# Gate products over all eight gather chunks, merge rows split chunk by chunk, low parts in quarters

## What was changed

1. The gate's 56 steps behind unit 0 are spread as 7, 7, 7, 7, 7, 7, 6 and 3 over the chunks (`GB_FILL`); four stand behind the last logits and one between the last `p_turns` and the last `values`. ScalarE evacuates a unit where it now ends (`GB_END`).
2. The prompt rows of the attention output are split into high and low parts chunk by chunk, as soon as the gate's last unit has read that chunk of `AXh` (`gb_last`); ScalarE makes the high parts of the last three.
3. Both last `p_turns` and `values` stand before the AO products. The last `o_transposes` stand behind five of the eight steps of the first AO half.
4. The low part of a block of weights is made by four instructions of 128 x 256, everywhere in the kernel, and within the chunks behind the gathers of the values.
5. The values of chunk 7, quarters 0 and 1, are gathered into the keys' buffers, after the last turn of those.

```diff
@@ -71,6 +71,20 @@
 P1_SLOT, P1_SLOT_USE = (2, 3, 4, 5, 0, 1, 2, 4, 5), (0, 0, 0, 0, 0, 0, 1, 1, 1)
 ORDER = (4, 0, 1, 2, 3)
 
+
+
+GB_FILL = ((2, 2, 1, 2), (1, 2, 2, 2), (2, 2, 1, 2), (2, 1, 2, 2), (2, 2, 1, 2), (2, 2, 1, 2), (2, 1, 1, 2), (1, 1, 1, 0))
+GB_END = {(1, 0): 1, (2, 0): 2, (3, 1): 3, (4, 1): 4, (5, 2): 5, (6, 3): 6}
+
+
+def v_home(i, b4):
+
+    return 0 if i == 7 and b4 < 2 else 1
+
+
+def kv_sets(v, b4):
+
+    return 8 + (1 - 2 * v) * (b4 < 2)
 
 
 def first_row(l):
@@ -410,6 +424,7 @@
         ls_mm, ls_max, ls_exp = sem("ls_mm"), sem("ls_max"), sem("ls_exp")
         pt_t, pt_e, pv_mm, os_e, ot_t, ot_e = (sem("pt_t"), sem("pt_e"), sem("pv_mm"), sem("os_e"),
                                                sem("ot_t"), sem("ot_e"))
+        gb_last, o_high = sem("gb_last"), sem("o_high")
         o_acc = sem("o_acc")
         qst_done, lp_mm, lp_max = sem("qst_done"), sem("lp_mm"), sem("lp_max")
         lp_exp, lp_inv, pp_norm = sem("lp_exp"), sem("lp_inv"), sem("pp_norm")
@@ -518,8 +533,10 @@
         def _(pool):
             def rest(s, n, slot):
                 pool.wait_ge(hi_done[s], n + 1)
-                pool.tensor_tensor(WL[slot][:, :, :], ST[s][:, :, :], WH[slot][:, :, :].bitcast(F32),
-                                   ALU.subtract).then_inc(lo_done[s], 1)
+                for k in range(0, KC, 2):
+                    e = pool.tensor_tensor(WL[slot][:, k:k + 2, :], ST[s][:, k:k + 2, :], WH[slot][:, k:k + 2, :].bitcast(F32),
+                                           ALU.subtract)
+                e.then_inc(lo_done[s], 1)
 
             def p1_rest(l, j):
                 rest(j % 2, l * USES[j % 2] + j // 2, P1_SLOT[j])
@@ -564,10 +581,11 @@
 
                 def gather(v, i, b4):
 
-                    pool.indirect_dma_start(KVB[v][b4][:].rearrange("p t d -> p (t d)"), None, (rows_k, rows_v)[v],
+                    to = v_home(i, b4) if v else 0
+                    pool.indirect_dma_start(KVB[to][b4][:].rearrange("p t d -> p (t d)"), None, (rows_k, rows_v)[v],
                                             bass.IndirectOffsetOnAxis(ap=IDXH[:, i % 4, 4 * (i // 4) + b4:4 * (i // 4) + b4 + 1],
                                                                       axis=0)
-                                            ).then_inc(kv_in[v][b4], 16)
+                                            ).then_inc(kv_in[to][b4], 16)
 
                 def k_gather(i, b4):
 
@@ -581,8 +599,14 @@
                     if i > 0:
                         pool.wait_ge(pv_mm, l * CHUNKS + i)
                         apart(pool, started)
-                    for b4 in range(4):
+                    for b4 in range(0 if i < CHUNKS - 1 else 2, 4):
                         gather(1, i, b4)
+
+                def v_last(b4):
+
+                    pool.wait_ge(kt_t, l * 64 + 8 * (CHUNKS - 1) + 2 * b4 + 2)
+                    apart(pool, started)
+                    gather(1, CHUNKS - 1, b4)
 
                 gb_rest(0)
                 for s in range(2):
@@ -595,15 +619,18 @@
                 for i in range(CHUNKS - 1):
                     k_gather(i + 1, 0)
                     k_gather(i + 1, 1)
-                    if i < CHUNKS - 2:
-                        gb_rest(i + 2)
+                    if i == 0:
+                        gb_rest(2)
                     else:
-                        rest(0, l * USES[0] + phase_use(0, AO), 0)
-                    if i > 0:
                         v_gathers(i)
                     k_gather(i + 1, 2)
                     k_gather(i + 1, 3)
+                    if 0 < i < CHUNKS - 2:
+                        gb_rest(i + 2)
+                v_last(0)
+                v_last(1)
                 v_gathers(CHUNKS - 1)
+                rest(0, l * USES[0] + phase_use(0, AO), 0)
                 rest(1, l * USES[1] + phase_use(1, AO), 1)
                 with pool.Fori(0, 3) as i:
                     for s in range(2):
@@ -978,6 +1005,8 @@
                         mm = pair_products(PS[0], s, AXh, AXl, k, first_row(l), half(l))
                         if k == KC - 1:
                             mm.then_inc(mm_done[s], 1)
+                        elif u == KC - 1:
+                            mm.then_inc(gb_last, 1)
                         gb_k[0] += 1
 
                 pe.wait_ge(cso_ready, l + 1)
@@ -998,7 +1027,7 @@
 
                 def k_turns(i, b4):
 
-                    pe.wait_ge(kv_in[0][b4], (l * CHUNKS + i) * 16 + 16)
+                    pe.wait_ge(kv_in[0][b4], (l * kv_sets(0, b4) + i) * 16 + 16)
                     for n in range(KVH):
                         if i + b4 > 0:
                             pe.wait_ge(kt_e, l * 64 + 8 * i + 2 * b4 + n - 1)
@@ -1053,30 +1082,32 @@
                                       start=True, stop=False)
                     for j in range(4):
                         for b4 in range(4):
+                            home = v_home(i, b4)
                             if j == 0:
-                                pe.wait_ge(kv_in[1][b4], (l * CHUNKS + i) * 16 + 16)
+                                pe.wait_ge(kv_in[home][b4], (l * kv_sets(home, b4) + (i if home else CHUNKS)) * 16 + 16)
                             mm = pe.matmul(out_s[32 * b4:32 * b4 + 32, :], EX[:, P * j + 32 * b4:P * j + 32 * b4 + 32],
-                                           KVB[1][b4][:, j, :], start=(j == 0 and i % 4 > 0), stop=(j == 3))
+                                           KVB[home][b4][:, j, :], start=(j == 0 and i % 4 > 0), stop=(j == 3))
                     mm.then_inc(pv_mm, 1)
 
-                def gb_fill(i, n):
-                    if i < CHUNKS - 1:
-                        gb_products(n)
-
                 for i in range(CHUNKS):
+                    f = GB_FILL[i]
                     k_turns(i, 0)
-                    gb_fill(i, 2)
+                    gb_products(f[0])
                     k_turns(i, 1)
                     if i > 0:
                         p_turns(i - 1)
-                    gb_fill(i, 2)
+                    gb_products(f[1])
                     if i > 0:
                         values(i - 1)
                     k_turns(i, 2)
-                    gb_fill(i, 2)
+                    gb_products(f[2])
                     k_turns(i, 3)
-                    gb_fill(i, 2)
+                    gb_products(f[3])
                     logits(i)
+                gb_products(4)
+                p_turns(CHUNKS - 1)
+                gb_products(1)
+                values(CHUNKS - 1)
                 assert gb_k[0] == KC * KC
 
                 pe.wait_ge(lo_done[0], use(0, phase_use(0, AO)) + 2)
@@ -1092,11 +1123,9 @@
                         mm = products(PS[0][:, h, 0:half(l)], 0, AXh, AXl, k, half_of(l, h).start, half_of(l, h).stop)
                     return mm
 
-                ao_half(0, 0, 4)
-                p_turns(CHUNKS - 1)
-                ao_half(0, 4, KC)
-                values(CHUNKS - 1)
+                ao_half(0, 0, 5)
                 o_transposes(1)
+                ao_half(0, 5, KC)
                 ao_half(1, 0, KC).then_inc(mm_done[0], 1)
                 unit(1, use(1, phase_use(1, AO)), l * PAIR_USES + slot_use(AO), AXh, AXl, r0=first_row(l), w=half(l))
                 apart(pe, started)
@@ -1528,10 +1557,14 @@
                     apart(act, started)
                     act.activation(halves(GE[:, live(l)]), PS[0][:, :, 0:half(l)], ACT.Exp, scale=-1.0).then_inc(evac_done[s], 1)
 
-                def gb_tail(u):
+                def gb_high(u):
 
                     s = u % 2
                     high(s, use(s, phase_use(s, GB) + u // 2 + 1), s, l * SLOT_USES[s] + slot_use(GB) + u // 2 + 1)
+
+                def gb_inv(u):
+
+                    s = u % 2
                     act.wait_ge(evac_done[s], l * PAIR_USES + slot_use(GB) + u // 2 + 2)
                     act.activation(GE[:, live(l)], GE[:, live(l)], ACT.Identity, bias=one[:, 0:1]).then_inc(inv_done, 1)
 
@@ -1576,19 +1609,49 @@
 
                 gb_evac(0)
                 act.wait_ge(qp_ready, l + 1)
+                def o_highs(c0, c1):
+
+                    for c in range(c0, c1):
+                        if c < KC - 1:
+                            act.wait_ge(gb_last, l * (KC - 1) + c + 1)
+                        else:
+                            act.wait_ge(mm_done[1], l * SLOT_USES[1] + slot_use(AO) + 1)
+                        rows = slice(first_row(l), RP)
+                        act.copy(AXh[:, c, rows], Q[:, c, rows]).then_inc(o_high, 1)
+
+                def gb_end(i, at):
+                    if (i, at) in GB_END:
+                        gb_evac(GB_END[i, at])
+
                 for i in range(CHUNKS):
                     k_copies(i, 0)
+                    gb_end(i, 0)
                     k_copies(i, 1)
                     if i > 0:
                         p_turned_copies(i - 1)
-                    gb_tail(i)
+                    gb_end(i, 1)
+                    if i < 5:
```

(46 more changed lines are left out.)

## What the kernel has to compute

```python
def _gathered_attention(q, kg, vg, valid):
    qg = q.reshape(B, Q, N_KV_HEADS, KV_GROUP, HEAD_DIM)
    logits = jnp.einsum('bqngd,bqjnd->bqngj', qg, kg).astype(jnp.float32) * (HEAD_DIM ** -0.5)
    logits = jnp.where(valid[:, :, None, None, :], logits, -jnp.inf)
    p = jax.nn.softmax(logits, axis=-1).astype(vg.dtype)
    return jnp.einsum('bqngj,bqjnd->bqngd', p, vg).reshape(B, Q, N_HEADS * HEAD_DIM)

def _merge_and_ffn(x, attn, cy, bg, ga, gb, w_oa, w_ob, w_o, ...):
    branch_a = attn @ w_oa
    branch_b = (bg * cy) @ w_ob
    mix = (jax.nn.sigmoid(ga) * branch_a + jax.nn.sigmoid(gb) * branch_b) @ w_o
    ...
```

## The kernel as it stood

| what | value |
|---|---|
| time, median of 3 runs | 2250.28 us (2248.76 to 2250.88) |
| time of the profiled execution | 2252.51 us |
| its span | 2250.7 us |
| TensorE matmul busy | 2165.3 us (96%) |
| VectorE busy | 1266.8 us (56%) |
| ScalarE busy | 835.6 us (37%) |
| GpSimd busy | 850.0 us (38%) |
| mean granted TensorE clock | 0.988 |
| last chain, by engine | PE 86%, DVE 6%, ACT 3%, issue 2%, DMA 1%, POOL 1% |

### Its profile

One profiled execution on the slowest core, in us unless ns is written; L12 is line 12 of the kernel. 1 busy time (PEld: TensorE's weight loads), 2 busy tenths in 40 slices (PEclk: granted clock), 3 DMA queues, 4 the chain that ended last, 5 costly groups with the idle time before them and its releaser, 6 DMA issues.

```text
span 2250.7 us, 44336 instructions
## 1 busy us (share of the span) xinstructions
PE 2165.3 (96%) x17087; PEld 2044.0 (91%) x17087; DVE 1266.8 (56%) x2227; ACT 835.6 (37%) x1515; POOL 850.0 (38%) x448
## 2 busy tenths in 40 slices
PE   7999999999899999999999999999998999999997
PEld 7989899987698999999999889999876989999996
DVE  3889566647676513222578995566666672223145
ACT  4244344435414423222253544444453252323233
POOL 3422222246544233333533232222563523343350
PEclk9999999999999999999999999999999999999998
DMA  5432222158723122222333222222784322323231
GB/s 144 145 84 70 62 63 61 57 160 303 268 66 104 57 84 84 84 84 85 116 98 113 78 76 61 67 58 67 235 305 173 103 76 70 89 84 90 88 103 40
DMA packets 331213, 239.50 MB, mean 106 GB/s; under 512 B 10648, under 2 KB 310920, under 8 KB 331064
## 3 DMA queue, kind: packets, MB, share of 16 engines
q1 hardware_dynamic: 303768, 152.85, 24.1%
q0 software_dynamic: 21248, 77.07, 9.4%
q10 hardware_dynamic: 6048, 7.48, 1.0%
HBM read 232.42 MB, written 4.96 MB: 105 GB/s over the span
## 4 chain that ended last, share of the span: by engine, by line
PE 86%; DVE 6%; ACT 3%; issue 2%; DMA 1%; POOL 1%; ACTq 0%; DVEq 0%; POOLq 0%
PE PS L649 62%; PE PS L630 10%; PE PS L1007 3%; PE PB L919 2%; PE PB L892 2%; PE PB L1058 1%; PE PB L1019 1%; PE PB L772 1%; DVE SQ L1770 1%; PE PB L904 1%; DVE X L1763 1%; DMA KVB<-in_cache_k_dram,IDXH 1%; PE PB L807 1%; DVE X L1783 1%; PE PB L649 1%
## 5 line engine op out<-in xcount | busy, mean ns | idle before, releaser
L521 POOL TENSOR_TENSOR WL<-ST,WH 128x1024 fp32r<-128x1024 f32 x290 | 705.8, 2436 | 1253.7 <-ACT WH L1197 1253.3
L1197 ACT CAST WH<-ST 128x1024 fp32r<-128x1024 f32 x290 | 303.4, 1048 | 789.9 <-PE PS L649 647.9
L649 PE MATMUL PS<-AXh,WH 128*128 128x280 f32 (+2 forms) x2656 | 575.6, 298 | 1.5 <-POOL WL L521 1.5
L649 PE MATMUL PS<-AXl,WH 128*128 128x280 f32 (+2 forms) x2656 | 555.0, 290 | 0.0
L649 PE MATMUL PS<-AXh,WL 128*128 128x280 f32 (+2 forms) x2656 | 553.7, 290 | 0.0
L649 PEld LDWEIGHTS PS<-AXh,WH 128*128 128x128 f32 x2656 | 416.1, 189 | 8.9 <-issue 4.9
L649 PEld LDWEIGHTS PS<-AXl,WH 128*128 128x128 f32 x2656 | 421.0, 189 | 0.0
L649 PEld LDWEIGHTS PS<-AXh,WL 128*128 128x128 f32 x2656 | 419.2, 188 | 0.0
L649 PE MATMUL PS<-AHh,WH 128*128 128x280 f32 (+1 forms) x1152 | 243.7, 293 | 3.5 <-DVE AHl L2236 3.5
L649 PE MATMUL PS<-AHl,WH 128*128 128x280 f32 (+1 forms) x1152 | 240.9, 290 | 0.0
L649 PE MATMUL PS<-AHh,WL 128*128 128x280 f32 (+1 forms) x1152 | 240.1, 290 | 0.0
(11 more groups left out here) (299 smaller groups left out, 3172.8 us busy)
## 6 DMA issues: line engine op xcount, KB each, us to landing
ST<-in_w_in_dram SPq DMA_DIRECT2D x114, 512.0 KB, 3.8
ST<-in_w_up_dram SPq DMA_DIRECT2D x64, 512.0 KB, 4.0
ST<-in_w_down_dram SPq DMA_DIRECT2D x64, 512.0 KB, 3.5
ST<-in_w_conv_out_dram SPq DMA_DIRECT2D x16, 512.0 KB, 3.6
ST<-in_w_attn_out_dram SPq DMA_DIRECT2D x16, 512.0 KB, 3.6
ST<-in_w_o_dram SPq DMA_DIRECT2D x16, 512.0 KB, 3.5
XIN<-in_x_prompt_dram ACTq DMA_DIRECT2D x4, 512.0 KB, 8.0
o_y_dram<-NAT ACTq DMA_DIRECT2D x3, 512.0 KB, 2.7
```

Of the source, the lines that this page charges most:

```text
L521: pool.tensor_tensor(WL[slot][:, :, :], ST[s][:, :, :], WH[slot][:, :, :].bitcast(F32), ALU.subtract).then_inc(lo_done[s], 1)
L649: mm = pe.matmul(out[:, h, 0:w], x[:, k, :], y[:, k, r0 + w * h:r0 + w * h + w], start=(k == 0 and y is hi and x is WH[slot]), stop=(k == ...
L1197: act.copy(WH[slot][:, :, :], ST[s][:, :, :]).then_inc(hi_done[s], 1)
```

## Timing with the edit

The edit hardly moved the run time (-0.35%).

| kernel | median | ratio to before, 95% interval |
|---|---|---|
| before | 2249.6 us (2245.7 to 2255.63) | 1 |
| changed | 2242.46 us (2236.89 to 2247.14) | 0.9965 (0.9956 to 0.9974) |

The change makes the kernel 7 to 8 us faster. The prediction said 2232 us, 18 us faster. The profiled execution of the changed kernel took 2236.89 us, with a span of 2234.8 us and a mean granted clock of 0.991; the profiled one of before had 0.988. The pair of spans overstates the gain (15.9 us), so the medians carry the verdict and the traces carry the reasons, as far as one execution of each kernel can: in the traces here the head of layer 0's attention stage (the turning of the conv state) stands at 484.3 and 484.5 us in the two kernels with whole low parts, and between 480.4 and 483.4 us in the four with quarters, so single executions of the same code up to there differ by up to 3 us.

What follows compares the result with a forecast made beforehand. TensorE was taken to bound the kernel. From 2250.3 us, 17 for the moved steps and 2 for quarters were subtracted and 1 of new waits added: 2232 us, range 2223 to 2243.

Steps and rivals of the forecast that it cites:

- 17 us from moving eight of the gate's steps: Chunk 7 and behind it: 6.5 of 7.7 us of waits plus 2 us of clock, 8.5 us a layer, two layers.
- the quarters bring 2 us in all: VectorE beside GpSimd subtractions: one-column instruction falls from 2.34 to about 0.6 us, some chains elsewhere freed; 2 us in all.
- the moved work's 2 us of clock a layer: Tail, 611 to 622 us: TensorE busy only 5.75 us, granted clock falls to 0.84, costing about 2 us more.
- the tail gains 8.5 us a layer: Chunk 7 and behind: eight gate steps fill 6.5 of 7.7 us of TensorE waits, and 2 us of clock return.
- get shorter by about 0.8 us a step: Chunks 0 to 5 lose one gate step each, chunk 6 two; each shortens by about 0.8 us a step.
- 1 us of new waits for the two layers: Middle chunks: gathers ask about 5% more than 314 GB/s, DMA share about 0.93; 1 us of waits added.
- the rival I had named: Shorter chunks find keys not landed; 14 chunks each wait about 2.3 us, about 2263 us; slower by over 0.2%: chance 0.03.

## Afterwards

### Why the prediction was half right

**The direction was right, the sum was more than twice too large, and its parts were wrong in opposite ways.** I forecast 17 us from moving eight of the gate's steps out of the chunks' middle into the tail, 2 us from quarters and 1 us of new waits: 18 us faster. Measured were 7 to 8 us. The main cause of the measured gain is the cutting of GpSimd's low parts into four instructions: with that alone, on the kernel before, the time fell from 2249.07 to 2238.6 us (0.9957, 0.9941 to 0.9973). The moved work brings nothing on top that can be told from nothing: with it the ratio is 0.9965 (0.9956 to 0.9974), as it fills idle time in the tail and loses as much in the chunks ahead of it.

**The step "the quarters bring 2 us in all" was mis-sized by five.** The mechanism was read rightly: a one-column VectorE instruction took 2.34 us beside a 2.36 us subtraction on GpSimd, and 0.6 to 0.8 us beside quarters, once 1.36. But I priced the one wait I had seen. Quarters took 126 us off VectorE's busy time over the whole kernel, and some of that was on TensorE's path in more than one stage. The profiled runs place it: with the quarters alone TensorE reached the head of layer 0's attention stage 3.3 us earlier (481.2 against 484.5 us) and spent 136.1 - 132.9 = 3.2 us less from the first key turn to the second AO unit of that layer; at the head of the stage in layer 1 it was 10.7 us ahead, and there it spent 3.9 us less. In the tail of a layer the wait for the exponentials fell from 2.8 to 1.7 us. Part is the clock: in chunk 7 and behind it the profile of before shows the granted clock at 0.84 to 0.88 in layer 0 and at 0.79 to 0.89 in layer 1, and that with quarters alone shows 1.00 there. Over all runs the mean clock differs by only 0.0007 (0.9891 and 0.9898), by my estimate some 1.5 of the 10 us, so this pair of profiles overstates the clock's part. In this pair, what I had booked as the moved work's 2 us of clock a layer was had without moving anything.

The Trainium skill, "SBUF — State Buffer", section "Who interferes with whom", says that a VectorE instruction with two inputs in SBUF contends with a GpSimd instruction that reads SBUF, and calls the pair of ports that the two share an exclusive lock. The traces agree: two-input instructions on one column took 2.3 to 3.0 us beside a subtraction of 2.4 us and 0.6 to 0.8 us beside quarters (1.36 us once), against 0.16 us alone, while the one-input reciprocal of 128 x 560 took 3.64 us beside the quarters and 3.64 to 3.65 without them.

**The step "the tail gains 8.5 us a layer" held as to mechanism.** The wait of 2.8 us for the exponentials fell to 0.4 us, that of 1.5 us for the accumulation vanished, and a stretch of 11 us there went from 5.75 to 9.80 us of busy TensorE. How long each part took, read from the timelines, in us for layer 0 / layer 1. The middle column runs from the first key turn of chunk 0 to that of chunk 7, the right one from there to the second unit of the attention output product:

| kernel | chunks 0 to 6 | chunk 7 to the second AO unit |
|---|---|---|
| before | 106.0 / 104.8 | 30.1 / 31.4 |
| quarters alone | 106.1 / 105.1 | 26.8 / 27.2 |
| changed | 107.0 / 105.1 | 28.1 / 27.6 |
| changed, low parts ahead of the values' gathers | 105.9 / 102.3 | 29.7 / 27.6 |
| changed, no low parts in chunks 1 to 5 | 103.5 / 104.6 | 28.2 / 27.6 |

Eight gate steps, 0.78 us each and 6.2 us in all, went from the middle column to the right one. Against before, the right column fell by 2.0 and 3.8 us in spite of them: 8.2 and 10.0 us gained, as forecast. But 3.3 and 4.2 us of that are in the quarters alone. Against those the right column rose by only 1.3 and 0.4 us: 4.9 and 5.8 us, 10.7 in all, are what the moved work itself filled. (The 29.7 us in the fourth row, a variant with the same tail, goes with a granted clock of 0.86 from 616 to 628 us in that execution.)

**The step that failed is that the middle chunks, with one gate step fewer, "get shorter by about 0.8 us a step", with "1 us of new waits for the two layers".** Against the quarters alone the seven chunks did not get 6.2 us shorter but 0.9 us longer in layer 0 and stayed the same in layer 1: 7.1 and 6.2 us, 13.3 in all, were lost, which eats the 10.7 us that the tail gained. Two mechanisms are seen in it, and only the second was on my list.

- The larger is the place of the low parts. Behind the values' gathers GpSimd subtracts just when VectorE finds the chunk's maximum. The held instructions lengthen the chain from 1.15 us to 1.7 to 2.8 us; exponentials, key copies and key turns follow one another, so the delay reaches TensorE: the waits ahead of the second key turns of chunks 2 to 6 rose from 0.3 to 0.5 us to 0.8 to 1.4 us in layer 0, by 4.1 us there, and by 4.5 us in layer 1. Without those low parts the kernel took 2236.3 us (ratio to before 0.9927 to 0.9952), clear of the changed kernel's 2242.5 us (0.9956 to 0.9974); with them put back ahead of the gathers in four of five chunks it took 2238.5 us (0.9931 to 0.9962), which by time alone is not clear of it. So by experiment the collision costs 4 to 6 us of the 13, less than the 8.6 us that its waits add up to. The traces agree with that size: chunks 2 to 6 of the two layers together took 153.2 us in the changed kernel, 148.2 us with the low parts put back and 147.2 us without them, where one step fewer a chunk would have given about 143. I had read that very collision in the profile, as something the change would mend, and did not ask where the moved instruction would land.
- The other is the gathers, the rival I had named. In a middle stretch of 15 us the DMA share was 0.97, where I had reckoned with 0.93, but waits for gathered rows are seen above all at the start. With one step fewer in chunk 0 the keys of chunk 1 are waited for by 0.8 and 1.1 us, against 0 and 0.4 us with quarters alone, and chunk 0 is no shorter for the step it lost (13.63 and 13.90 us, against 13.65 and 13.94). The size of this wait scatters: it was 1.4 to 2.1 us in the two variants without the collision, whose code up to there is the same, and in one such chunk of each of them the granted clock was 0.90. Behind the start the supply does not hold the chunks at 15 us: with the low parts put back, chunks 2 and 3 of layer 0 take 14.3 and 14.4 us. Later ones still show waits of 0.2 to 0.35 us for gathered rows here and there.

A wait of 1.56 us in the middle of the first values' products of layer 0 came too. It follows matmuls that had already passed their waits, the trace names no releaser, and it does not occur in layer 1; the two variants without the collision show it too, with 0.5 and 1.4 us. It is left open, as are the 4 us by which chunks 2 to 6 stayed above 143 us even without the low parts.

What I took to be 1 us for two layers was thus some 13 us, the moved work's 17 us were 10.7 once the quarters' share of the tail is taken off, and the 2 us for the quarters were 10. Together, the quarters give 10.5 us, and the moved work fills 10.7 and loses 13.3: 10.5 + 10.7 - 13.3 = 7.9 us, where 7 to 8 were measured. That it fits so well is in part luck, as the parts come from single executions. The quarters' error hid most of the others.

### What to carry to other kernels

When an instruction of one engine is moved, look up what runs on every other engine at its new time, not only what it frees at the old one: here a subtraction off the critical path was put beside a chain of four short instructions that is on it. Cut long GpSimd instructions where VectorE has short ones to slip between, even though GpSimd then works 31% longer (706 to 924 us): it was idle for more than half of the span. And when one change does two things, price each on the whole kernel, and run each alone: the busy time of VectorE (1267 us, of which quarters took 126) was a sign that the cheaper half was worth more than one wait. Last, before a wait that is longer in a variant is put down to its edit, see whether any code ahead of the wait differs: the keys of chunk 1 were waited for between 0.8 and 2.1 us by identical code.

### What the runs showed of the hardware

The price of long GpSimd instructions depends on where they stand: cutting them into four was worth 10 us at the old place (2249.1 to 2238.6 us) and 32 us at the new one (2274.7 to 2242.5 us), for the same 290 subtractions. The cut costs GpSimd time as well: a quarter takes 827 to 830 ns in the mean, four of them 3.3 us against 2.44 us for the whole. The shortest quarter took 0.71 us and the longest 1.78, so part of the cost is the cut itself (at their best four in a row took 2.8 us) and part, it seems, is that GpSimd is now held by VectorE in turn; no run separates the two.
